# Selected attention taken two heads at a time, with the two heads' products alternating between the two halves of the TensorE array

**Profiler page.** The page is one execution under the profiler, slowest core; times in us unless marked ns, Lnnn a source line. Parts: engine busy times, 40 slices in busy tenths (PEclk is TensorE's granted clock), DMA queues, the critical chain, the costliest instruction groups (busy, mean ns, idle before and its releaser), DMA issues.

```text
span 1686.2 us, 31123 instructions
## 1 busy us (share of the span) xinstructions
PE 1602.7 (95%) x10916; PEld 1481.5 (88%) x10916; DVE 1171.0 (69%) x2390; ACT 828.9 (49%) x1451; POOL 291.6 (17%) x418
## 2 busy tenths in 40 slices
PE   6998999889999999997999999899999999999996
PEld 6898877679989999886899999899999888888885
DVE  3567977666546666674499999688888756565655
ACT  4534454565444444554447776533333454545452
POOL 1100143300010000000000000388888200000000
PEclk9998799899999999997999999999999999999998
DMA  6798221124345555341255555444444555555652
GB/s 246 211 203 187 72 80 49 51 88 163 126 140 192 182 183 179 125 162 62 65 164 172 175 187 181 146 142 141 138 137 138 173 189 196 190 195 190 196 190 98
DMA packets 70684, 257.24 MB, mean 153 GB/s; under 512 B 8240, under 2 KB 8448, under 8 KB 70352
## 3 DMA queue, kind: packets, MB, share of 16 engines
q1 hardware_dynamic: 67536, 245.92, 45.2%
q0 software_dynamic: 3072, 10.35, 2.9%
HBM read 253.62 MB, written 1.57 MB: 151 GB/s over the span
## 4 chain that ended last, share of the span: by engine, by line
PE 88%; DVE 5%; DMA 3%; ACT 2%; issue 1%; POOL 1%; DVEq 0%; SPq 0%; ACTq 0%; POOLq 0%
PE bank L358 17%; PE bank L359 16%; PE bank L360 16%; PE bank L875 7%; PE bank L874 7%; PE bank L876 7%; PE bank L853 3%; DMA ring_raw<-in_stream 2%; PE bank L397 1%; DVE ring_lo L1428 1%; PE bank L399 1%; PE bank L413 1%; PE bank L398 1%; PE bank L503 1%; ACT ring_hi L986 1%
## 5 line engine op out<-in xcount | busy, mean ns | idle before, releaser
L1428 DVE TENSOR_TENSOR ring_lo<-ring_raw,ring_hi 128x1024 fp32r<-128x1024 f32 x467 | 572.7, 1230 | 239.5 <-ACT ring_hi L986 236.9
L358 PE MATMUL bank<-operand_hi,ring_hi 128*128 128x256 f32 x2192 | 639.2, 292 | 40.4 <-DVE operand_lo L1470 21.4
L359 PE MATMUL bank<-operand_lo,ring_hi 128*128 128x256 f32 x2192 | 626.7, 286 | 0.0
L360 PE MATMUL bank<-operand_hi,ring_lo 128*128 128x256 f32 x2192 | 626.6, 286 | 0.0
L986 ACT ACTIVATE ring_hi<-ring_raw 128x1024 fp32r<-128x1024 f32 x467 | 489.1, 1049 | 122.4 <-PE bank L360 66.0
L358 PEld LDWEIGHTS bank<-operand_hi,ring_hi 128*128 128x128 f32 x2192 | 426.2, 194 | 50.5 <-DVE ring_lo L1428 29.8
L359 PEld LDWEIGHTS bank<-operand_lo,ring_hi 128*128 128x128 f32 x2192 | 426.3, 194 | 0.2
L360 PEld LDWEIGHTS bank<-operand_hi,ring_lo 128*128 128x128 f32 x2192 | 425.8, 194 | 0.0
L971 POOL TENSOR_SCALAR onehots<-iota_k,routeT 128x128 f32<-128x128 f32 x256 | 206.0, 820 | 611.2 <-ACT routeT L1368 569.5
L874 PE MATMUL bank<-ring_hi,hidden_hi 128*128 128x512 f32 x512 | 199.2, 389 | 0.0
L875 PE MATMUL bank<-ring_lo,hidden_hi 128*128 128x512 f32 x512 | 199.2, 389 | 0.0
(11 more groups left out here) (283 smaller groups left out, 1886.8 us busy)
## 6 DMA issues: line engine op xcount, KB each, us to landing
ring_raw<-in_stream SPq DMA_DIRECT2D x467, 512.0 KB, 3.5
arena<-bias_rows POOLq DMA_DIRECT2D x8, 384.0 KB, 12.2
arena<-in_memT POOLq DMA_DIRECT2D x1, 1024.0 KB, 8.2
arena<-in_xT POOLq DMA_DIRECT2D x1, 1024.0 KB, 11.5
arena<-in_w POOLq DMA_DIRECT2D x2, 512.0 KB, 6.6
out_rows<-arena SPq DMA_DIRECT2D x2, 512.0 KB, 2.7
bias_rows<-arena POOLq DMA_DIRECT2D x1, 512.0 KB, 7.1
arena<-arena POOLq DMA_DIRECT2D x4, 128.0 KB, 4.6
```

What stands on the lines that cost most here:

```text
L358: pe.matmul(out, wh, xh, start=start, stop=False, **kw)
L359: pe.matmul(out, wh, xl, start=False, stop=False, **kw)
L360: return pe.matmul(out, wl, xh, start=False, stop=stop, **kw)
L1428: dve.tensor_tensor(w_lo[:, slot, :], raw[:, slot, :], w_hi[:, slot, :].bitcast(F32), ALU.subtract)\
```

**Old kernel.**

| | before |
|---|---|
| median of three runs | 1680.27 us |
| the profiled execution | 1688.65 us |
| its span | 1686.2 us |
| mean granted TensorE clock | 0.969 |
| TensorE busy | 1602.7 us (95%) |
| TensorE weight loads busy | 1481.5 us (88%) |
| VectorE busy | 1171.0 us (69%) |
| ScalarE busy | 828.9 us (49%) |
| GpSimd busy | 291.6 us (17%) |
| TensorE's share of the chain that ended last | 88% |

**Computes.**

```python
def compress_blocks(blocks, pos, w1, w2):
    z = blocks + pos[None, None, :, None, :]
    z = jnp.einsum("bnlgd,lde->bnge", z, w1)          # 32 positions of 64 features
    return jax.nn.silu(z) @ w2

def nsa_attention(q, kc, vc, ks, vs, kw, vw, gate_logits, cmp_pos, cmp_w1, cmp_w2, rel_bias):
    k_cmp = compress_blocks(kc[:, cidx], cmp_pos[0], cmp_w1[0], cmp_w2[0])
    v_cmp = compress_blocks(vc[:, cidx], cmp_pos[1], cmp_w1[1], cmp_w2[1])
    s_c = jnp.einsum("bsgrd,bngd->bgrsn", qg, k_cmp).astype(jnp.float32) * scale + bias_c
    p_cmp = masked_softmax(s_c, dist_c >= 0)
    o_cmp = jnp.einsum("bgrsn,bngd->bsgrd", p_cmp.astype(v_cmp.dtype), v_cmp)
    ...  # o_slc (keys ks, values vs) and o_win (kw, vw): the same with 256 keys
    o = g[:, :, 0] * o_cmp + g[:, :, 1] * o_slc + g[:, :, 2] * o_win
```

**Modification.** The scores of two heads are issued together and alternate between them product by product, so one product reads partitions 0 to 63 and the next 64 to 127; the values likewise alternate between the output partitions 0 to 63 and 64 to 127. The compression alternates keys (output partitions 0 to 63) and values (64 to 127) over its 16 steps, where before all steps of the keys came first; the second layer of the values reads partitions 64 to 127. Banks are dealt anew: the compressed scores share a bank with the first branch, and the transposed compressed probabilities lie in the last 128 columns of the banks of the other two, which makes each head's copies out two instead of three. The loops of TensorE, VectorE and ScalarE go by pairs, with a gate unit on each side of the values.

```diff
--- before.py
+++ after.py
@@ -140,8 +140,7 @@
         onehot = at(6144, 512)
         relb = at(6656, NH)
         brow = at(6688, 512)
-        pT = at(4096, 2, 2, 384)
-        pcT = at(5632, 2, S)
+        pT = at(4096, 2, 2, 512)
         xprob = at(29936, 2, 512)
         xpT = at(4096, 2, 512)
 
@@ -445,18 +444,20 @@
             for kv in range(2):
                 pe.wait_ge(z_in[kv], 64)
                 take(kv)
-                for l in range(CMP_BLOCK // 2):
-                    m = pe.matmul(bank[kv][0:HD, 0:(G + 1) * NCMP], w1[:, kv, l, :],
+            for l in range(CMP_BLOCK // 2):
+                for kv in range(2):
+                    m = pe.matmul(bank[kv][kv * HD:(kv + 1) * HD, 0:(G + 1) * NCMP], w1[:, kv, l, :],
                                   z[kv][:, :, 2 * l:2 * l + CMP_STRIDE * (NCMP - 1) + 1:CMP_STRIDE],
                                   start=l == 0, stop=l == CMP_BLOCK // 2 - 1)
-                m.then_inc(cmp_h, 1)
+                    if l == CMP_BLOCK // 2 - 1:
+                        m.then_inc(cmp_h, 1)
             drained(0)
             take(2, "kcmp")
             pe.matmul(bank[2][:, 0:G * NCMP], w2[0:HD, 0, :], cmid[0:HD, 0, :], start=True, stop=True).then_inc(cmp_o, 1)
             drained(1)
             take(3, "vcmp")
             for g in range(G):
-                m = pe.matmul(bank[3][0:NCMP, g * HD:(g + 1) * HD], cmid[0:HD, 1, g * NCMP:(g + 1) * NCMP], w2[0:HD, 1, 0:HD],
+                m = pe.matmul(bank[3][0:NCMP, g * HD:(g + 1) * HD], cmid[HD:P, 1, g * NCMP:(g + 1) * NCMP], w2[HD:P, 1, 0:HD],
                               start=True, stop=True)
             m.then_inc(cmp_o, 1)
             drained(*range(8))
@@ -465,45 +466,56 @@
                 c, s = hh // 2, hh % 2
                 return c, slice(s * HD, (s + 1) * HD), 2 * (c // 4) + s, c // 4
 
-            def nsa_scores(hh):
-                c, r, g, gp = head(hh)
+            def nsa_scores(pair):
+
+                for hh in (2 * pair, 2 * pair + 1):
+                    for b in range(2):
+                        take(2 * (hh % 2) + b, ("s", b, hh))
                 for b, kT in enumerate((ksT, kwT)):
-                    take(b, ("s", b, hh))
-                    pe.matmul(bank[b][:, 0:P], qT[r, c, 0:P], kT[r, gp, 0:P], start=True, stop=True)
-                    pe.matmul(bank[b][:, P:3 * P], qT[r, c, P:S], kT[r, gp, :], start=True, stop=True)
-                b = 6 + hh % 2
-                take(b, ("sc", hh))
+                    for q0, n in ((slice(0, P), slice(0, P)), (slice(P, S), slice(P, 3 * P))):
+                        for hh in (2 * pair, 2 * pair + 1):
+                            c, r, g, gp = head(hh)
+                            pe.matmul(bank[2 * (hh % 2) + b][:, n], qT[r, c, q0], kT[r, gp, 0:n.stop - n.start], start=True, stop=True)
                 for t in range(TT):
-                    m = pe.matmul(bank[b][:, 256 + t * NCMP:256 + (t + 1) * NCMP], qT[r, c, t * P:(t + 1) * P],
-                                  kcmp[r, gp * NCMP:(gp + 1) * NCMP], start=True, stop=True)
-                m.then_inc(scores, 1)
+                    for hh in (2 * pair, 2 * pair + 1):
+                        c, r, g, gp = head(hh)
+                        m = pe.matmul(bank[2 * (hh % 2)][:, 384 + t * NCMP:384 + (t + 1) * NCMP], qT[r, c, t * P:(t + 1) * P],
+                                      kcmp[r, gp * NCMP:(gp + 1) * NCMP], start=True, stop=True)
+                        if t == TT - 1:
+                            m.then_inc(scores, 1)
 
             def nsa_transposes(hh):
                 s = hh % 2
                 pe.wait_ge(scaled, hh + 1)
                 for b in range(2):
-                    take(2 + b, ("pT", b, hh))
-
-                    for n, src in enumerate((0, 1, 2)):
-                        pe.transpose(bank[2 + b][:, n * P:(n + 1) * P], prob[:, s, 384 * b + src * P:384 * b + (src + 1) * P], ident[:])
-                for t in range(TT):
-                    m = pe.transpose(bank[6 + s][0:NCMP, t * P:(t + 1) * P], prob[:, s, 768 + t * NCMP:768 + (t + 1) * NCMP], ident[:])
+                    take(4 + b, ("pT", b, hh))
+                    if hh == 0:
+                        pe.transpose(bank[4 + b][:, 384:512], ident[:], ident[:])
+                    for n in range(3):
+                        pe.transpose(bank[4 + b][:, n * P:(n + 1) * P], prob[:, s, 384 * b + n * P:384 * b + (n + 1) * P], ident[:])
+                    m = pe.transpose(bank[4 + b][0:NCMP, 384:512], prob[:, s, 768 + b * NCMP:768 + (b + 1) * NCMP], ident[:])
                 m.then_inc(probsT, 1)
 
-            def nsa_values(hh):
-                c, r, g, gp = head(hh)
-                s = hh % 2
-                if s == 0:
-                    take(4, ("o", c))
-                o = bank[4]
-                for name in (("pT", 0, hh), ("pT", 1, hh), ("sc", hh)):
-                    emptied(pe, name)
+            def nsa_values(pair):
+
+                take(6, ("o", pair))
+                o = bank[6]
+                both = (2 * pair, 2 * pair + 1)
+                for hh in both:
+                    for b in range(2):
+                        emptied(pe, ("pT", b, hh))
                 for b in range(2):
-                    v0 = slice(b * 256 + g * HD, b * 256 + (g + 1) * HD)
-                    pe.matmul(o[r, 0:S], vrows[:, 0, v0], pT[:, s, b, 0:S], start=b == 0, stop=False, skip_group_check=True)
-                    pe.matmul(o[r, P:S], vrows[:, 1, v0], pT[:, s, b, S:S + P], start=False, stop=False, skip_group_check=True)
-                pe.matmul(o[r, 0:S], vcmp[0:NCMP, gp, r], pcT[0:NCMP, s, :], start=False, stop=True,
-                          skip_group_check=True).then_inc(attended, 1)
+                    for kt in range(2):
+                        for hh in both:
+                            c, r, g, gp = head(hh)
+                            v0 = slice(b * 256 + g * HD, b * 256 + (g + 1) * HD)
+                            n = (slice(0, S), slice(S, S + P))[kt]
+                            pe.matmul(o[r, kt * P:S], vrows[:, kt, v0], pT[:, hh % 2, b, n], start=b == 0 and kt == 0, stop=False,
+                                      skip_group_check=True)
+                for hh in both:
+                    c, r, g, gp = head(hh)
+                    pe.matmul(o[r, 0:S], vcmp[0:NCMP, gp, r], pT[0:NCMP, hh % 2, :, 384:512], start=False, stop=True,
+                              skip_group_check=True).then_inc(attended, 1)
 
 
             nsa_scores(0)
@@ -519,18 +531,21 @@
                     pe.matmul(o, a_hi[:, c, t0], w_lo[:, s, n0], start=False, stop=False)
                     m = pe.matmul(o, a_lo[:, c, t0], w_hi[:, s, n0], start=False, stop=c == KC - 1)
             m.then_inc(unit_done, 1)
-            nsa_scores(1)
-            project_rows(U["v"], 2, "v")
-            nsa_transposes(0)
+            project_rows(U["v"], 6, "v")
             drained(4, 5)
-            for hh in range(NH):
-                if hh + 2 < NH:
-                    nsa_scores(hh + 2)
-                if hh + 1 < NH:
-                    nsa_transposes(hh + 1)
-                nsa_values(hh)
-                if gate_unit(hh) is not None:
-                    project_cols(U["gattn"] + gate_unit(hh), 5, ("gate", gate_unit(hh)))
+
+            def gate_slot(n):
+                if gate_unit(n) is not None:
+                    project_cols(U["gattn"] + gate_unit(n), 7, ("gate", gate_unit(n)))
+
+            for pair in range(NH // 2):
+                nsa_transposes(2 * pair)
+                if pair + 1 < NH // 2:
+                    nsa_scores(pair + 1)
+                nsa_transposes(2 * pair + 1)
+                gate_slot(2 * pair)
+                nsa_values(pair)
+                gate_slot(2 * pair + 1)
 
             pe.wait_ge(csum_done, 1)
             drained(0, 1)
@@ -934,7 +949,7 @@
                         ins = pool.tensor_scalar(v, v, rinv[:, s, 2 * b + t:2 * b + t + 1], 1.0, ALU.mult, ALU.mult)
                 ins.then_inc(scaled, 1)
 
-                for pair, after_head in enumerate((1, 2, 9, NH - 1)):
+                for pair, after_head in enumerate((1, 2, 11, NH - 1)):
                     if hh == after_head:
                         pool.wait_ge(taps, 2 * CONV_W * (pair + 1))
                         if pair == 0:
@@ -1079,8 +1094,9 @@
 
             for kv in range(2):
                 act.wait_ge(cmp_h, kv + 1)
-                after(act.activation(posterm[0:HD, kv:kv + 1], bank[kv][0:HD, G * NCMP:G * NCMP + 1], ACT.Copy))
-                act.activation(cmid[0:HD, kv, :], bank[kv][0:HD, 0:G * NCMP], ACT.Silu, bias=posterm[0:HD, kv:kv + 1])\
+                r = slice(kv * HD, (kv + 1) * HD)
+                after(act.activation(posterm[r, kv:kv + 1], bank[kv][r, G * NCMP:G * NCMP + 1], ACT.Copy))
+                act.activation(cmid[r, kv, :], bank[kv][r, 0:G * NCMP], ACT.Silu, bias=posterm[r, kv:kv + 1])\
                    .then_inc(bank_free[kv], 1)
```

(91 more changed lines are left out.)

**Estimate beforehand.** TensorE was taken as the nearest limit before, and the heads' loop, with VectorE's longer row of work, after. The sum was 1680.3 - 20 (heads) + 2 (clock) - 1 (compression) = 1661 us, moved to 1662, range 1650 to 1675.

**Outcome.** The edit saved 1.5% of the run time.

The kernel after takes 1653.98 us, the median of four runs (1650.96 to 1658.65); the kernel before, beside it, 1678.94 us. The ratio is 0.9854, with a 95% interval of 0.9829 to 0.9878: 1.5% faster, 25 us.

What follows compares the result with a forecast made beforehand.

Steps and rivals of the forecast that it cites:

- The halves overlap, and a pair's scores and values take half the time: Heads' loop on TensorE: with alternating halves, each pair's scores and values take about half of 7.74 us.
- All of TensorE's 31 us: Heads' loop: overlapping halves remove 3.9 us a pair, 31 us in all, leaving TensorE at least 13.3 us a pair.
- The rival, that without overlap the coarser order would lead to 1688 us: Halves do not overlap; second head's probabilities add about 1 us wait a pair: 1688 us; slower by over 0.2% had 0.08.
- Not all of TensorE's gain is kept, as VectorE becomes the limit: Heads' loop: VectorE's 11.9 us a pair and more of its work in a row keep part of the gain away.
- 14.5 to 15 us a pair for that limit: Heads' loop after the change: expected time a pair, bound by this loop, against 17.2 us before.
- the forecast 20: Stage of the heads: eight pairs at 2.5 us each, about 20 us gained.
- 2 us given back for a lower clock: TensorE: idling may lower its granted clock, which was 0.93 in the heads' window; 2 us lost.
- 1 us from the compression: Compression: interleaving keys and values gains 1 us, as ScalarE's SiLU of the keys no longer overlaps the values' products.
- The taps finish about when they did: Convolution taps on VectorE: they end at about the same time as before; no size given.

**Why the prediction hit the time and missed one of its two causes.**

The gain has two causes, and the prediction named one: products that use the two halves of the TensorE array overlap, and the coarser order by pairs, with what came with it, is faster by itself. In the time of the whole kernel they are of about the same size, 13 to 14 us for the order and 11 to 12 for the overlap. All numbers here are of the stage of the heads (first transpose of probabilities to the sum for the convolution's norm) and of one profile each, if nothing else is said. "Short taps" are kernels in which each tap of the convolution but the first of a chunk works on 32 of its 256 columns. The last column is an estimate: TensorE's busy time with the part at half clock counted half.

| kernel | stage, us | TensorE busy | TensorE idle | VectorE busy | clock | busy at half clock | busy, all at full clock |
|---|---|---|---|---|---|---|---|
| before | 136.1 | 123.9 | 12.2 | 93.4 | 0.92 | 18.0 | 114.9 |
| after, both heads in one half | 120.3 | 111.1 | 9.2 | 97.1 | 0.98 | 2.9 | 109.6 |
| after, products of the two heads in turn | 108.2 | 95.0 | 13.2 | 98.7 | 0.98 | 0.0 | 95.0 |
| after | 109.4 | 90.4 | 19.0 | 96.8 | 0.92 | 13.0 | 84.0 |
| short taps: before | 128.8 | 119.5 | 9.3 | 65.2 | 0.96 | 9.2 | 114.9 |
| short taps: one half | 116.9 | 111.1 | 5.8 | 68.9 | 0.98 | 3.4 | 109.4 |
| short taps: after | 94.4 | 85.6 | 8.8 | 69.1 | 0.98 | 3.4 | 83.9 |

The last column comes out the same with full and with short taps to 0.2 us, which supports the way it is estimated.

- **The halves overlap, and a pair's scores and values take half the time: right.** They take 1.93 and 2.10 us a pair; one head took 1.93 and 2.08. With both heads put into one half, all else kept, they took 3.68 and 3.82 and the kernel 1667.2 us instead of 1654.0. The Trainium skill states for a small dimension of 64 or less a tiling factor of 2 and a speedup of up to 2x (TensorEngine Tiling (Array Packing), "Theoretical Speedup"). The trace agrees, with 1.9 for the scores (3.68 / 1.93) and 1.8 for the values.
- **All of TensorE's 31 us were put to the overlap, and the coarser order only to the costs: wrong, the step that failed.** By the last column TensorE's work fell by 30.9 us, so the sum was right, but 25.6 of them are the overlap's (109.6 to 84.0) and 5.3 the new order's. With no overlap at all the new order was still faster than before: ratio 0.9922 (0.9892 to 0.9951), 13 to 14 us of the whole time, and 15.8 us of the stage. Of these 15.8 us 5.3 are the work just named (114.9 to 109.6): at full clock and without a wait a pair takes 15.18 us against twice 7.98 for a head. The new order has fewer and longer groups of like products, which fits, but was not tried apart. 3.0 are idle time: among the heads TensorE waited 12.2 us before and 3.1 with both heads in one half, but 6.1 us came new at the end of the stage. The remaining 7.5 us are the half clock, which cost 9.0 us before and 1.5 here; that the order brought this is not shown, as such stretches came in every profile, between one and five of them. With the half clock left out (it cost 6.5 us after the change) the order has 8.3 us of the stage and the overlap 15.9. The mean clock of the whole kernel in the timed runs was 0.971 both before and with both heads in one half, so the clock makes at most a small part of the 13 to 14 us. These things changed together in the new order and were not run apart: the order by pairs in the loops of all engines, the banks, two copies a head instead of three, and the output's bank, for whose copy TensorE had waited 4.5 us. The compression's alternation too stands in the 13 to 14 us, though not in the 15.8. The rival, that without overlap the coarser order would lead to 1688 us, is refuted by the same run.
- **Not all of TensorE's gain is kept, as VectorE becomes the limit: right.** The overlap freed 20.6 us of TensorE's busy time (111.1 to 90.4) and 9.7 of them came back as idle time, so 10.9 are left. With short taps the same step gave 22.5 us. VectorE was busy 94% of the time in a stretch of five pairs, and the cut of the taps took 10.2 us of idle time off TensorE after the change but only 2.9 before (15.0 and 7.3 us of the stage, the rest at a higher clock).
- **14.5 to 15 us a pair for that limit: too long.** From the first transposes of one pair (215.56) to those six pairs on (293.84) it took 13.05 us a pair. VectorE's work was 12.3 us of each (74.0 in the six), with 0.7 us of waits; the prediction had 11.9 us of work and added 2.6 to 3.1 us of waits. With it the stage gained 26.7 us instead of the forecast 20, most of the 8 us by which the time lies below the forecast.
- **2 us given back for a lower clock: not found in this stage, and not decided for the whole.** The clock of the stage was 0.92 before and after, though TensorE idles more; the half clock (1.2 GHz) came at other places and cost 6.5 us instead of 9.0. Over the timed runs the mean clock of the whole kernel was 0.969 after (four runs) and 0.971 before (fourteen). Whether fewer idle gaps would have kept the half clock away was not tried.
- **1 us from the compression: not shown.** Its first layer fell from 8.45 to 4.55 us and the first score came 2.0 us earlier, but the stretch behind ran at a clock of 0.67, and took 0.5 us more than before, where it ran at 0.71. With the compression put back in turn alone that clock was 0.80, and the first transposes came 35.1 us after the start of the compression instead of 38.0 (one run each; time 1652.25 us); in the kernel before, whose compression is in turn as well, they came after 39.5.
- **The taps finish about when they did: wrong.** The new loop gives a pair 12 taps where the old gave two heads 14. Before, the last tap ended 9 us ahead of the last values; after, ten taps were left behind them. TensorE stood idle for 6.1 us at the end of the stage, and the next step took 4.9 us at a clock of 0.66 instead of 3.4 at 1.00.

So the time, 1654 us against 1662, was within the range, and in part by luck: the errors ran in both directions. VectorE's loop was tighter than thought, the tail longer, and what the order gained by itself was credited to the overlap.

**What to carry to other kernels.**

Products that use 64 rows or 64 columns of the array are worth putting next to ones that use the other half, but the gain ends where the next engine's work begins: count that engine's busy time in the loop, here 12 us a pair, before booking TensorE's. To learn what a regrouping gives beside the overlap, take the overlap away by moving the operands into one half and not by writing the products in another order, since products of different halves overlapped here in either order. Flexible filler work (the taps) has to be counted anew when a loop's structure changes, or its rest lands where another engine waits for it.

**What the runs showed of the hardware that was not expected.**

TensorE started matmuls out of program order where they use different halves of the array. With the products of a pair's two heads written one head after the other, a compressed-score product of the first head (line 482 of the kernel) started at 216.25 us, while products with the full keys (line 478), all ahead of it in the source, started up to 216.68. A pair's scores took 2.69 us so; with both heads in one half they took 3.68, with alternation 1.93. The Trainium skill says that matmuls start and end in program order, strictly first in, first out (TensorE: Matmul & The Clock Gate, Part 3, "The mechanism"). This trace disagrees for products in different halves, and the measurement decides.
